# Hybrid attention and short-convolution layer on eight cores: Q's first weights in half transfers, squares of x placed later

## The diff under test

For k = 0 and 1, Q's weights come in two transfers of 256 columns each, with a semaphore each; ScalarE and VectorE split each half by itself, and TensorE runs its three passes over the first half and then over the second. For the other k the work on Q is as before. The first of the four squares of x moves from before the split of k = 2 to behind that of k = 3, and the third from before the split of k = 5 to behind it; VectorE's addition of the third moves with it.

```diff
--- before.py
+++ after.py
@@ -95,6 +95,8 @@
 WARM_UP = 13
 
 KV_FIRST = 3
+
+HALF_Q = 2
 
 TH = 4
 STEPS_CONV = CONV_K
@@ -205,6 +207,7 @@
         x_in = [sem(f"x_in{k}") for k in range(KT)]
         kv_in = [sem(f"kv_in{k}") for k in range(KT)]
         q_in = [sem(f"q_in{k}") for k in range(KT)]
+        q_in_second = [sem(f"q_in_second{k}") for k in range(HALF_Q)]
         w_in_sbuf = [sem(f"w_in_sbuf{i}") for i in range(RAW)]
         g_in_in = sem("g_in_in")
         consts_in = sem("consts_in")
@@ -293,6 +296,16 @@
 
             return (kv_hi_done, k) if k else (first_kv_hi, 1)
 
+        def q_pieces(k):
+
+            if k < HALF_Q:
+                return (0, QC // 2, q_in[k]), (QC // 2, QC, q_in_second[k])
+            return (0, QC, q_in[k]),
+
+        def q_count(k):
+
+            return k + 1 + min(k + 1, HALF_Q)
+
         def split_slot(j):
             return (j - FEED // 2) % SPLIT
 
@@ -332,7 +345,7 @@
                 elif slot < FEED:
 
                     k = min(KT - 1, ((slot + 1) * D_MODEL - 1) // FC)
-                    sp.wait_ge(q_lo_done, k + 1)
+                    sp.wait_ge(q_lo_done, q_count(k))
                     sp.wait_ge(kv_lo_done, k + 1)
                 sp.dma_start(w_raw[:, slot], w_items[j]).then_inc(w_in_sbuf[slot], 16)
 
@@ -341,8 +354,9 @@
                 sp.dma_start(x[:, k], x_t[:, k]).then_inc(x_in[k], 16)
                 sp.dma_start(feed_raw[:, k, QC:].rearrange("p (j c) -> p j c", c=P),
                              w_items[4:6, :, rows].rearrange("j p c -> p j c")).then_inc(kv_in[k], 16)
-                sp.dma_start(feed_raw[:, k, 0:QC].rearrange("p (j c) -> p j c", c=P),
-                             w_items[0:4, :, rows].rearrange("j p c -> p j c")).then_inc(q_in[k], 16)
+                for c0, c1, landed in q_pieces(k):
+                    sp.dma_start(feed_raw[:, k, c0:c1].rearrange("p (j c) -> p j c", c=P),
+                                 w_items[c0 // P:c1 // P, :, rows].rearrange("j p c -> p j c")).then_inc(landed, 16)
             for j in range(FEED, N):
                 load_w(j)
                 if j == ROPE_AFTER:
@@ -432,8 +446,10 @@
                 if k:
                     act.wait_ge(kv_in[k], 16)
                     act.activation(feed_split[:, k % RING, 0, QC:], feed_raw[:, k, QC:], ACT.Copy).then_inc(kv_hi_done, 1)
-                act.wait_ge(q_in[k], 16)
-                act.activation(feed_split[:, k % RING, 0, 0:QC], feed_raw[:, k, 0:QC], ACT.Copy).then_inc(q_hi_done, 1)
+                for c0, c1, landed in q_pieces(k):
+                    act.wait_ge(landed, 16)
+                    act.activation(feed_split[:, k % RING, 0, c0:c1], feed_raw[:, k, c0:c1], ACT.Copy)\
+                        .then_inc(q_hi_done, 1)
 
             def split_w(j):
                 act.wait_ge(w_in_sbuf[j % RAW], 16 * ((j - FEED) // RAW + 1))
@@ -568,13 +584,13 @@
             start()
             split_feed(0)
             split_feed(1)
-            square_x(0)
             split_feed(2)
             split_feed(3)
+            square_x(0)
             split_feed(4)
             square_x(1)
+            split_feed(5)
             square_x(2)
-            split_feed(5)
             split_feed(6)
             square_x(3)
             split_feed(7)
@@ -688,9 +704,12 @@
                                   feed_split[:, k % RING, 0, QC:].bitcast(F32), ALU.subtract).then_inc(kv_lo_done, 1)
                 if k == 0:
                     low_x()
-                dve.wait_ge(q_hi_done, k + 1)
-                dve.tensor_tensor(feed_split[:, k % RING, 1, 0:QC], feed_raw[:, k, 0:QC],
-                                  feed_split[:, k % RING, 0, 0:QC].bitcast(F32), ALU.subtract).then_inc(q_lo_done, 1)
+                pieces = q_pieces(k)
+                for i, (c0, c1, _) in enumerate(pieces):
+                    dve.wait_ge(q_hi_done, q_count(k) - len(pieces) + i + 1)
+                    dve.tensor_tensor(feed_split[:, k % RING, 1, c0:c1], feed_raw[:, k, c0:c1],
+                                      feed_split[:, k % RING, 0, c0:c1].bitcast(F32), ALU.subtract)\
+                        .then_inc(q_lo_done, 1)
 
             def split_w(j):
                 dve.wait_ge(w_hi, j - FEED + 1)
@@ -1092,10 +1111,11 @@
                                        skip_group_check=True)
                     return mm
 
-                def q(v, w, first=False):
+                def q(v, w, c0, c1):
                     for b in range(BLOCKS):
-                        mm = pe.matmul(q_bank[b], (x_hi, x_lo)[v][:, k, (1 + b) * P:(2 + b) * P], hl[:, w, 0:QC],
-                                       start=k == 0 and first, stop=last and w == 1)
+                        mm = pe.matmul(q_bank[b][:, c0:c1], (x_hi, x_lo)[v][:, k, (1 + b) * P:(2 + b) * P],
+                                       hl[:, w, c0:c1], start=k == 0 and v == 0 and w == 0 and c0 == 0,
+                                       stop=last and w == 1, skip_group_check=True)
                     return mm
 
                 pe.wait_ge(x_hi_done, k + 1)
@@ -1107,19 +1127,25 @@
                             ((0, 1, x_lo_done), (1, 0, kv_lo_done)):
                         pe.wait_ge(low, k + 1)
                         kv(v, w)
-                    pe.wait_ge(q_hi_done, k + 1)
-                    q(0, 0, True)
-                    q(1, 0)
+                    pieces = q_pieces(k)
+                    for i, (c0, c1, _) in enumerate(pieces):
+                        count = q_count(k) - len(pieces) + i + 1
+                        pe.wait_ge(q_hi_done, count)
+                        q(0, 0, c0, c1)
+                        q(1, 0, c0, c1)
+                        pe.wait_ge(q_lo_done, count)
+                        mm = q(0, 1, c0, c1)
                 else:
-                    pe.wait_ge(q_hi_done, k + 1)
-                    q(0, 0)
+                    pe.wait_ge(q_hi_done, q_count(k))
+                    q(0, 0, 0, QC)
                     pe.wait_ge(x_lo_done, k + 1)
                     kv(1, 0)
-                    q(1, 0)
+                    q(1, 0, 0, QC)
                     pe.wait_ge(kv_lo_done, k + 1)
                     kv(0, 1)
-                pe.wait_ge(q_lo_done, k + 1)
-                q(0, 1).then_inc(fed, 1)
+                    pe.wait_ge(q_lo_done, q_count(k))
+                    mm = q(0, 1, 0, QC)
+                mm.then_inc(fed, 1)
 
             def product(j, k0, k1):
                 if k0 == 0:
```

## What the kernel has to compute

```python
xn = rms_norm(h, norm_g)
proj = einsum('bsd,de->bse', xn, w_in)
q, k, v, g_attn, b_gate, c_gate, h_in, g_conv = split(proj, offs)
q, k = partial_rope(q, pos), partial_rope(k, pos)
attn = sliding_window_sink_attention(q, k, v, sinks)      # window of 128
y_attn = attn * silu(g_attn)
y_conv = b_gate * causal_short_conv(c_gate * h_in, conv_w) * silu(g_conv)
h = h + einsum('bse,ed->bsd', concatenate([y_attn, y_conv]), w_out)
return rms_norm(h, final_g)
```

## The kernel as it stood

| | us |
|---|---|
| median of 3 runs | 130.3 |
| lowest, highest | 128.21, 132.38 |
| profiled execution, its own time | 128.4 |
| its span, slowest core (all: 125.2 to 126.9) | 126.9 |
| TensorE matmul busy | 117.7 (93%) |
| VectorE busy | 94.9 (75%) |
| ScalarE busy | 80.2 (63%) |
| chain that ended last: TensorE, DMA | 86%, 6% |

### Profiler output for the unedited kernel

The page is one execution under the profiler, slowest core; times in us unless marked ns, Lnnn a source line. Parts: engine busy times, 40 slices in busy tenths (PEclk is TensorE's granted clock), DMA queues, the critical chain, the costliest instruction groups (busy, mean ns, idle before and its releaser), DMA issues.

```text
span 126.9 us, 2760 instructions; the slowest of 8 cores (125.2 to 126.9 us)
## 1 busy us (share of the span) xinstructions
PE 117.7 (93%) x832; PEld 110.5 (87%) x832; DVE 94.9 (75%) x181; ACT 80.2 (63%) x172; POOL 19.6 (15%) x33
## 2 busy tenths in 40 slices
PE   4976999999999999999999999999999999999920
PEld 4955888899999999999999999999998988888910
DVE  1333799940799969998997989999879999950560
ACT  4145998734999259949778779998856536202440
POOL 3000000025000000240007028252610010000110
PEclk9999999999999999999999999999999999999997
DMA  2699989899999997945189281473800000000044
GB/s 69 142 189 303 250 231 303 268 260 316 323 311 337 333 222 262 363 187 168 36 218 325 92 285 50 141 231 124 305 31 3 3 0 0 0 5 0 0 165 168
DMA packets 13199, 22.27 MB, mean 176 GB/s; under 512 B 1520, under 2 KB 8816, under 8 KB 13184
## 3 DMA queue, kind: packets, MB, share of 16 engines
q1 hardware_dynamic: 12896, 21.89, 56.7%
q10 hardware_dynamic: 288, 0.20, 0.5%
HBM read 21.04 MB, written 1.05 MB: 174 GB/s over the span
## 4 chain that ended last, share of the span: by engine, by line
PE 86%; DMA 6%; SPq 2%; ACT 1%; issue 1%; POOLq 0%; DVE 0%; ACTq 0%; DVEq 0%
PE ps_proj L1132 45%; PE ps_s L1221 9%; PE ps_s L1097 8%; DMA w_raw<-in_w_items 6%; PE ps_t L1221 4%; PE ps_t L1090 4%; PE ps_s L1191 3%; PE ps_o L1214 3%; PE ps_r L1221 2%; PE ps_o L1221 2%; PE ps_o L1090 2%; PE ps_t L1202 1%; PE ps_r L1154 1%; SPq L341 1%; PE ps_s L1179 1%
## 5 line engine op out<-in xcount | busy, mean ns | idle before, releaser
L1132 PE MATMUL ps_proj<-x_hi,w_split 128*128 128x256 f32 (+1 forms) x320 | 59.8, 284 | 0.0
L1132 PEld LDWEIGHTS ps_proj<-x_hi,w_split 128*128 128x128 f32 x320 | 50.3, 190 | 0.2
L1132 PE MATMUL ps_proj<-x_lo,w_split 128*128 128x256 f32 (+1 forms) x160 | 45.2, 282 | 0.0
L697 DVE TENSOR_TENSOR w_split<-w_raw,w_split 128x1024 fp32r<-128x1024 f32 x28 | 33.6, 1222 | 3.4 <-ACT w_split L444 3.4
L444 ACT ACTIVATE w_split<-w_raw 128x1024 fp32r<-128x1024 f32 x28 | 29.1, 1066 | 4.0 <-PE ps_r L1221 2.0
L1132 PEld LDWEIGHTS ps_proj<-x_lo,w_split 128*128 128x128 f32 x160 | 30.4, 190 | 0.1
L1097 PE MATMUL ps_s<-w_split,x_hi 128*128 128x512 f32 x32 | 10.2, 400 | 1.5 <-ACT w_split L436 1.5
L390 POOL TENSOR_TENSOR x<-x,r_all 128x256 f32<-128x256 f32 x4 | 3.8, 950 | 37.3 <-DVE x L797 37.3
L1221 PE MATMUL ps_s<-w_split,mix_hi 128*128 128x512 f32 x32 | 9.2, 393 | 0.0
L692 DVE TENSOR_TENSOR w_split<-w_raw,w_split 128x512 fp32r<-128x512 f32 x8 | 5.5, 691 | 4.0 <-ACT w_split L436 3.9
L436 ACT ACTIVATE w_split<-w_raw 128x512 fp32r<-128x512 f32 x8 | 5.1, 632 | 4.9 <-DMA w_raw<-in_w_items 4.8
(11 more groups left out here) (143 smaller groups left out, 212.1 us busy)
## 6 DMA issues: line engine op xcount, KB each, us to landing
w_raw<-in_w_items SPq DMA_DIRECT2D x28, 512.0 KB, 6.6
w_raw<-in_w_items SPq DMA_DIRECT2D x8, 256.0 KB, 6.7
x<-in_x_t SPq DMA_DIRECT2D x8, 192.0 KB, 6.1
w_raw<-in_w_items SPq DMA_DIRECT2D x8, 128.0 KB, 5.8
h<-in_x_own SPq DMA_DIRECT2D x1, 1024.0 KB, 8.6
x<-in_g_final SPq DMA_DIRECT2D x1, 512.0 KB, 6.3
out<-h SPq DMA_DIRECT2D x2, 256.0 KB, 2.1
out<-h SPq DMA_DIRECT2D x1, 320.0 KB, 2.5
```

Source lines behind the costliest of these rows:

```text
L697: dve.tensor_tensor(w_split[:, split_slot(j), 1], w_raw[:, j % RAW], w_split[:, split_slot(j), 0].bitcast(F32), ALU.subtract).then_inc(w_l ...
L1132: mm = pe.matmul(bank(j), w_split[:, split_slot(j), w, k * P:(k + 1) * P], (x_hi, x_lo)[v][:, k, W - n:], start=k == 0 and i == 0, stop=k ...
```

## On the chip

Slower: a run takes 0.69% more time than it did.

| | before | after the change |
|---|---|---|
| median, us (22 runs each) | 130.14 | 129.77 |
| lowest, us | 127.81 | 128.28 |
| ratio after to before, undisturbed runs | | 1.0069, 95% interval 1.0037 to 1.01 |
| profiled execution, its own time | 128.4 | 128.85 |
| its span, slowest core (all cores) | 126.9 (125.2 to 126.9) | 127.3 (125.3 to 127.3) |

The two kernels take the same time within 2%. By the ratio the changed one takes 0.7% longer. The ratio leaves out disturbed runs (those with one half of the chip slower at a lower clock, or over 1.5% above the same kernel's fastest run, 127.81 and 128.28 us), so it leans on those two fastest runs. The medians of all runs lie 0.3% the other way, the eleven fastest runs of each kernel average 129.20 us before and 129.21 us after, and all runs but the one of 140.7 us average 130.04 and 129.64 us.

A forecast was written before the change was run, and what follows sets the result against it. The prediction took TensorE to bound the kernel, with the queue behind its waits in the feed. From a typical 129.4 us it took 0.5 (0.64 less some 0.1), giving 128.9 us, between 127.2 and 131.2.

The forecast's parts named there:

- a gain of 0.5 us: Whole kernel: 0.64 us won in the feed less some 0.1 for later waits, most of it reaching the end.
- TensorE's three waits at k = 0 and 1: Feed: waits of 0.9 and 0.64 us for Q's high part, 0.3 us between for K and V; queue behind all.
- the 0.9 us at Q of k = 0: Feed, k = 0: TensorE's wait for Q's high part, 0.9 us, won by the halves but saving little.
- the next wait, for K and V of k = 1: Feed, k = 1: weights still land at 9.44 us, so this wait grows from 0.3 to about 1.2 us.
- the 0.64 us at Q of k = 1: Feed, k = 1: wait for Q's high part, 0.64 us, won if the first half lands a little before 11 us.
- The products keep their columns: TensorE's products in the feed: their columns stay the same under the halves; no time was given for this.
- less some 0.1 for waits further on: TensorE after the early gain: later waits take some 0.1 us off the 0.64, leaving 0.5 us.
- The other side: Queue and ScalarE: two more transfers delay later landings, the square ahead of k = 4 causes a wait; about 0.8 us lost, 130.2.
- the splits of k = 4 to 6 would be just in time: ScalarE in the feed: the squares moved later make these splits just in time; no loss was counted.

## Looking back

### Why the prediction was wrong

The forecast was a gain of 0.5 us. The measured 129.77 us lay inside the range, and the medians differ by 0.37 us in that direction, but the ratio of the runs has the changed kernel 0.7% longer (1.0069, interval 1.0037 to 1.01), and the traces show no gain: the products behind the feed began 0.19 us later. The main cause: TensorE began k = 2 of the feed 0.42 us earlier in the mean over the cores, and then waited 0.42 us for transfers further on, which land later once Q's first weights come in half transfers.

- **What bounds the feed.** The prediction said that the queue stands behind TensorE's three waits at k = 0 and 1. That was right: with Q's weights of these k in half transfers the waits fell from 1.09 to 0.47 us in the mean over the cores, and with the work by halves but whole transfers they were back at 0.89 us.
- **Where the early gain comes from.** The prediction gave the 0.9 us at Q of k = 0 away to the next wait, for K and V of k = 1, and counted the 0.64 us at Q of k = 1. Over all cores it was the other way round: the wait at Q of k = 0 fell from 0.72 to 0.07 us, the one for K and V of k = 1 stayed (0.22 and 0.23 us, their weights landing at 8.36 us in place of 8.70), and the one at Q of k = 1 did not shrink (0.15 and 0.17 us; before the change two of the eight cores had it). That the waits fell by 0.62 us in sum, near the 0.64 counted, is luck.
- **The gain at k = 2.** The work of k = 2 started at 12.05 us in place of 12.47, so 0.42 us. TensorE's own time from its first product to k = 2, waits taken off, was 5.71 us in place of 5.50 in the mean. "The products keep their columns" left out that they run in twice as many instructions: in the four profiles with the work by halves this time was 5.68 to 5.81 us, in the four with whole work 5.50 to 5.63. It varies from core to core more than that (5.14 to 6.03 us before the change), so this cost of some 0.2 us is roughly known.
- **The step that failed: "less some 0.1 for waits further on".** This term measured 0.42 us, as much as the gain at k = 2. Five of the eight cores waited for Q's weights of k = 3, by 0.37 to 0.97 us (0.35 in the mean over all), and two waited for the first item behind the feed (0.07 in the mean, 0.42 us on the slowest core). The kernel before had 0.03 us of such waits. So the step from the feed to the item products began at 28.89 us against 28.86, and the item products at 29.30 against 29.11 in the mean, 30.42 against 30.03 on the slowest core. The 0.2 us by which they began later than the gain and the waits account for stands in no single idle time over 0.15 us. From there to the end both kernels take 96.8 to 96.9 us on their slowest cores, 97.0 and 97.1 us in the mean.
- **Why the later waits came.** TensorE, earlier by 0.42 us, caught up with a queue that was no earlier: Q's weights of k = 2 landed at 12.04 us and before at 12.18. And from there the queue was slower: Q's weights of k = 3 landed at 14.43 us in place of 14.01. From Q of k = 2 to Q of k = 3 it took 1.8 to 1.9 us in the three profiles with whole transfers and all of x, and 2.4 to 2.5 us in the three with half transfers and all of x, on two chips at least; x of k = 4 landed at 14.5 to 14.8 us and at 15.3 to 15.4 us. These are means over cores that differ by 1.0 to 2.5 us among themselves. Half transfers with the work left whole were enough for it. When the transfers of x from k = 3 on were left out, the changed kernel had no wait at k = 3 or behind the feed on any core, and its waits in the feed were 0.38 us against 0.82 in the kernel before with the same transfers left out. In that pair Q of k = 3 landed 1.5 us after Q of k = 2 in both kernels, but both landed 0.4 us later with the half transfers.
- **The other side, as named.** It said that two more transfers would hold up the queue's issues and delay every landing behind them. The issues were held up: each extra one took SyncE about 0.5 us, so that in the mean x of k = 2 was issued at 4.98 us in place of 4.00 and x of k = 3 at 6.48 in place of 5.58. By Q of k = 3 they were level (7.57 us in both kernels), as before the change the issues of x, K and V of k = 3 took 1.9 us. But no landing up to Q of k = 2 came later for it (x of k = 2 landed at 10.45 us in place of 10.86), and the ones that came clearly later, Q of k = 3 and x of k = 4, had been issued no later: x of k = 4 at 8.09 us, before at 8.52. The bytes moved more slowly in between: level up to 10 us (1.61 MB for each core in both), 2.65 MB by 14 us in place of 2.85, nearly level again by 17 us (3.55 and 3.56).
- **The squares.** That the splits of k = 4 to 6 would be just in time, with no loss, held: with only the squares moved no core waited after k = 1, and the time was 135.2 us against 135.25 on the same chip. With the half transfers and the work by halves but the squares in their old places, the late wait was 0.52 us in the mean.

These are the issues of x of k = 2, 3 and 4 on core 0, in the kernel before and then in the changed one (start, us that the issue took):

```profile
4.00 0.50 SPq L341 DMA_DIRECT2D x<-in_x_t  x1
5.54 1.32 SPq L341 DMA_DIRECT2D x<-in_x_t  x1
9.11 1.64 SPq L341 DMA_DIRECT2D x<-in_x_t  x1
```

```profile
4.99 0.47 SPq L354 DMA_DIRECT2D x<-in_x_t  x1
6.49 0.51 SPq L354 DMA_DIRECT2D x<-in_x_t  x1
8.02 0.51 SPq L354 DMA_DIRECT2D x<-in_x_t  x1
```

The stretch from 9 to 12 us shows the slower queue. The rows are those of core 0, of the kernel before and then of the changed one: the window, its length, busy time of TensorE, its weight loads, VectorE, ScalarE and GpSimd, granted clock, busy share of the DMA engines, GB/s.

```profile
9.00:12.00 3.00, 2.02 (x13) 1.40 (x11) 0.77 (x3) 1.24 (x3) 0.00 (x0) 1.00 1.07 298
```

```profile
9.00:12.00 3.00, 3.00 (x27) 3.00 (x26) 2.02 (x5) 1.22 (x4) 0.00 (x0) 1.00 0.88 216
```

TensorE is busy for the whole stretch in place of 2.02 us, which is what the change was to bring; but the queue moves 216 GB/s in place of 298 at a DMA share of 0.88 in place of 1.07. Core 0 shows it more sharply than most, and from 6 to 9 us its queue had been the faster one (258 GB/s in place of 180); in the mean over the eight cores it is 245 GB/s in place of 289 from 9 to 12 us. The Trainium skill (Perfetto Trace Analysis, section DMA Optimizations) says that splitting transfers may let some start sooner, and may let the whole finish sooner if the DMA engines are generally idle. This case fits it from the other side: they were busy for 0.83 of the stretch from 6 to 9 us and 1.07 of that from 9 to 12 us on core 0 before the change, and TensorE's work on k = 2 began sooner but the feed did not end sooner.

What stays open: why the queue is slower from 10 us on after half transfers. No run varied their number or place, and none tells the half transfers themselves from the later issues of k = 1 to 3 that come with them. Nor do the half transfers explain the wait for the first item behind the feed: with whole transfers and the work by halves two cores waited for it as well (0.14 us in the mean), and it landed at 25.8 to 26.4 us in the profiles with whole transfers and at 26.2 to 26.7 us in those with halves. The 0.9 us that the ratio stands for is not found either: the traces account for 0.2 us (later start of the item products, mean of the cores) to 0.4 us (slowest core), in one execution of each kernel, and neither half transfers alone (1.0001, 0.9928 to 1.0074) nor the work by halves alone (1.0013, 0.9954 to 1.0072) showed a loss by itself.

### What to carry to other kernels

A wait that a transfer ends is only won if the transfers behind it come earlier too. Before splitting a transfer to start sooner, look up when the next ones land and how long before their use: here Q's weights of k = 3 were split by 15.84 us and used at 16.44 us on the slowest core, 0.6 us apart. Over the cores it was 0.14 to 1.23 us, 0.66 in the mean, and 0.14 us is also what stands between the two where TensorE waits for them. An earlier start of 0.42 us and a landing later by 0.42 us used up the 0.5 us to spare. A wait should also be read on all cores, not on the slowest alone, before it is counted as a gain: the 0.64 us that was counted stood on one core, and one other had 0.54 us.

### What was not expected of the hardware

Two more transfers of the same total bytes made x of k = 4, the seventh transfer behind them, land 0.5 to 0.9 us later in three profiles of three (15.30 to 15.40 us against 14.52 to 14.84), though in the changed kernel its issue began no later (8.09 us, before at 8.52) and ended level (9.42 and 9.43). The landings were level again by x of k = 6 (19.34 us before, 19.35 after). And one chip ran the same kernel in 135.25 us where others took 129.75 to 130.14, with a granted clock of TensorE of 0.90 to 0.95 in the mean of a core's span in place of 0.99; its traces show stretches at 0.81.
